# Turning the weighted expert rows of a block tile by tile as each arrives, and only the fourth tile's in the loop that uses them

## The chip, the cores and the metric

The kernel runs on one core of a Trainium2 chip. The metric is device time in microseconds (us), the median of the runs shown. TensorE is written PE, VectorE DVE, ScalarE ACT, GpSimd POOL and the queue that issues loads SP, as in the profile.

## The reference, cut to what matters

Two blocks run one after the other on 512 tokens of width 1024. The first ends in a mixture of experts: each token goes to two of 32 experts, and the weighted sum of their outputs is added to the residual through a gate. The second begins with a projection of that sum, normalised.

```python
# first block, its end
for g in range(N_GROUPS):
    ...
    hid = jax.nn.silu(a) * u * combine[:, g, :, None]
    y = y + jnp.einsum('tef,efd->td', hid, w_down[sl])
...
x = x + gt2[:, None, :] * ffn
return rms_norm(x, g_final)
# second block, its start
proj = jnp.einsum('bsd,de->bse', x, w_in[layer])
```

## The kernel before

**Layout.** Activations are kept with features on the 128 partitions: RA holds the residual as 8 tiles (index k, `KT` = 8) of 128 features by 512 tokens. Each PSUM bank `ps0` to `ps7` holds 128 by 512 numbers. Token tiles have 128 tokens (index t, `TT` = 4).

**Experts.** Each expert has 64 slots, and two experts (a pair p, 0 to 15) share the 128 rows of a tile. The outputs of pairs 0 to 13 are stored in DRAM (`expert_rows`), where rows are ordered by expert and slot. When the last store has landed, POOL issues eight indirect gathers (line 2608), two for each token tile t: the first chosen expert's rows go to `top_rows[0]` (in RC), the second's to `top_rows[1]` (in RG). For each t, ACT scales the first by its weight (`weighted`, line 1597), DVE scales the second and adds (`top_two`, line 2223, semaphore `y_ok`). So RG then holds, with tokens on the partitions, the weighted sum for a token tile.

**The last two pairs.** Pairs 14 and 15 are not stored. Their outputs stay on chip: ACT and DVE split them into a high and a low part (`late_z`, in RH; lines 1603, 1605 and 2231, which read `ps4` and `ps5` and release them through `z_ev`), and PE brings them to their tokens by a product with a 0/1 matrix (`slots_by_token`, in RD, semaphore `late_ok`).

**Feature rows.** `feature_rows(k)` makes the finished expert sum for feature tile k in one bank, `ps[Y_BANKS[k]]`, with `Y_BANKS` = (0, 1, 6, 7, 2, 3, 4, 5): four transposes turn the 128 by 128 blocks of RG for t = 0 to 3 (line 1121), and four matmuls of 512 columns add the late pairs (line 1125). The first call waits for all four token tiles (`y_ok` at `TT`). Then DVE adds the bank to the residual (line 2247, semaphore `yt_full` ahead of it, `x1_ok` behind), ACT makes the high part of the normaliser's input (line 1620) and its square (line 1621), DVE the low part (line 2253, semaphore `x_lo`).

**What follows on PE.** `feature_rows` runs for k = 0, 1, 2. Then `split_two` (lines 708 to 710) computes the first two output tiles of the second block's projection together: for each k it waits for `x_lo` of k and issues six matmuls of 512 columns, and between two k it calls `feature_rows(k + 3)` while there is one. After it come the sums for the norm (line 1136), and the rest of the projection.

**Order.** Every engine runs its own hand-written list in order, and semaphores join them. On DVE the list around the change is: `late_rest` for pair 14, `top_two(0)`, `late_rest` for pair 15, `top_two(1)`, a weight split (`lo`, line 1788), `top_two(2)`, `top_two(3)`, then line 2247 for k = 0, another `lo`, and from there line 2247 for k and line 2253 for k - 1 in turn. On PE, `down` of pair 15 (line 1048) stands directly ahead of the first `feature_rows`.

Of the kernel before, what the change touches and what calls it, by code (L numbers as in the profile page):

```python
# [26 lines left out]
P = 128  # L27
T = 512
TT = T // P
D = 1024  # L30
KT = D // P
# [9 lines left out]
EXP_PAIRS, QUADS = N_EXP // 2, N_EXP // 4  # L41
# [35 lines left out]
def build(nc, xT_d, vec_d, rows_d, pos_d, rel_d, wr_d, wdt_d, pre_d, moe_d, post_d, out_d):  # L77
    ctx = ExitStack()
    with ctx:
        def sb(name, shape, dt=F32):  # L80
            return ctx.enter_context(nc.sbuf_tensor(name, shape, dt))

        def sem(name):
            return ctx.enter_context(nc.semaphore(name))
# [24 lines left out]
        ident = sb("ident", [P, P])  # L109
# [11 lines left out]
        ps = [ctx.enter_context(nc.psum_tensor(f"ps{i}", [P, T], F32)) for i in range(8)]  # L121
# [90 lines left out]
        top_rows = [r.rearrange("p (t d) -> p t d", t=TT) for r in (RCf, RGf)]  # L212
# [30 lines left out]
        late_ok = sem("late_ok")  # L243
# [5 lines left out]
        y_ok = sem("y_ok")  # L249
# [62 lines left out]
        z_ev = sem("z_ev")  # L312
# [121 lines left out]
        Y_BANKS = (0, 1, 6, 7, 2, 3, 4, 5)  # L434
# [22 lines left out]
        def dn_at(p):  # L457

            return LOADS.index((p, 4))
# [45 lines left out]
        def bank(e):  # L505
            if PE_XT <= e < PE_BT:
                return ps[e - PE_XT]
            if PE_YT <= e < PE_ZB:
                return ps[YT_BANKS[e - PE_YT]]
            return ps[(e - PE_Q2) % 4] if PE_Q2 <= e < PE_OT2 else ps[6 + e % 2]  # L510
# [144 lines left out]
        def _(pe):  # L655
            mm = nc.tensor.matmul
# [250 lines left out]
            for i in range(KT):  # L907
# [7 lines left out]
                for s in range(2):  # L915
                    for k in range(4 * s, 4 * s + 4):
# [3 lines left out]
                        out = ps[b + 2 + s][:, :]  # L920
# [24 lines left out]
            for i in range(KT):  # L945
# [7 lines left out]
                t, hf = i // 2, i % 2  # L953
# [8 lines left out]
               stop=True).then_inc(pos_full, 1)  # L962
# [76 lines left out]
            def down(p, at, q=0):  # L1039
                pe.wait_ge(ht_ev, p + 1 + q)  # L1040
                for f in range(2):
                    pe.wait_ge(*moe_landed(at + f, q))
                for hf in range(2):
                    if p:
                        pe.wait_ge(z_ev, 2 * (p - 1) + hf + 1 + q * 2)
                    for f in range(2):
                        for u in range(2):
                            last = mm(ps[4 + hf][u * SLOTS:(u + 1) * SLOTS, :],  # L1048
                                      hidT[:, p % 2, f, u * SLOTS:(u + 1) * SLOTS],
                                      moe_tile(at + f, u, hf), start=(f == 0), stop=(f == 1))  # L1050
                    if hf == 0:
                        last.then_inc(dn_half, 1)
                last.then_inc(moe_used, 2)
# [20 lines left out]
            n_over = pe.value_load(nqi[0:1, 0:1], min_val=1, max_val=MAX_UNITS)  # L1074
# [22 lines left out]
            for u in range(2):  # L1097
                for t in range(TT):
                    mm(ps[6][:, 4 * u:4 * u + 4], OHr[:, 1, t, u * P:(u + 1) * P].bitcast(F32), late_w[:, t, :], start=(t == 0),
                       stop=(t == TT - 1))  # L1100
# [8 lines left out]
            turn_hidden(last_p + 1, n_over)  # L1109
            down(last_p + 1, dn_at(last_p + 1), n_over)  # L1110

            def feature_rows(k):

                out = ps[Y_BANKS[k]]
                if k == 0:
                    pe.wait_ge(y_ok, TT)
                    pe.wait_ge(late_ok, 3)
                if k in (0, 4):
                    pe.wait_ge(z_ev, 2 * EXP_PAIRS - 1 + k // 4 + n_over * 2)
                for t in range(TT):  # L1120
                    mm(out[:, t * P:(t + 1) * P], top_rows[1][:, t, k * P:(k + 1) * P], ident[:, :], start=(t == 0),
                       stop=False, is_transpose=True)
                for u in range(2):
                    for s in range(2):
                        last = mm(out[:, :], late_z[:, u, s, k * P:(k + 1) * P], slots_by_token[:, u, :], start=False,
                                  stop=(u == s == 1))
                last.then_inc(yt_full, 1)
# [3 lines left out]
            for k in range(3):  # L1131
                feature_rows(k)
            split_two(PE_Q2, M_Q2, x2, lambda k: (x_lo, k + 1), lambda k: feature_rows(k + 3) if k + 3 < KT else None)
            pe.wait_ge(sum_ok, 2)
            for a in range(2):
# [35 lines left out]
            for i in range(8):  # L1171
                e = PE_XT + i
                free_bank(e)
                t, hf = i // 2, i % 2
# [54 lines left out]
            for c in range(TT):  # L1229
# [3 lines left out]
                for h in range(SSM_H):  # L1233
                    if h % 4 == 0:
                        pe.wait_ge(mm_ok, 4 * c + h // 4 + 1)
                    last = mm(ps[4 + h // 8][:, (h % 8) * 64:(h % 8) * 64 + 64], decay[:, h, :], xg_tok[:, c, h, :],
                              start=True, stop=True)
# [21 lines left out]
            for i in range(8):  # L1259
                e = PE_YT + i  # L1260
                t, hf = i // 2, i % 2
# [10 lines left out]
            for i in range(KT):  # L1272
# [4 lines left out]
                for last in range(2):  # L1277
# [9 lines left out]
                    out = ps[i % 2] if s else bank(e)  # L1287
# [1477 lines left out]
```

## Time and profile before

| | us |
|---|---|
| median of 3 runs | 1289.07 (1288.01 to 1290.4) |
| the profiled execution | 1283.11 |
| its span, first to last instruction | 1281.3 |
| PE busy, share of the span | 94% |
| mean granted TensorE clock, share of full | 0.979 |

The rows come from one profiled execution. Its time is 5.96 us below the median of the runs shown, and 1.8 us of it lie outside the span. Times of the rows are us from the span's start.
### The profile page before, as it was taken

Reading aid. Unit: us, or ns where it says so; the run is one execution under the profiler, and the core shown is the slowest. Engines: PE = TensorE matmul, PEld = TensorE weight load, DVE = VectorE, ACT = ScalarE, POOL = GpSimd, SP = SyncE. Lnnn points to the kernel's source line nnn. Section 1 sums busy time; section 2 is a strip of 40 time slices with the busy share of each in tenths; the row PEclk is TensorE's granted clock in tenths of the full one; section 3 lists DMA queues with packets and bytes.
Section 4 is the critical chain, followed back from the end, with each engine's and each line's share of the span. In section 5 each row is a group of like instructions: output and inputs, shape, how many; then the busy total and the mean of one; then the engine's idle time right before and its main releaser. Section 6 shows DMA issues by size and latency. Waiting matters only on the chain.

```text
span 1281.3 us, 17052 instructions
## 1 busy us (share of the span) xinstructions
PE 1201.3 (94%) x6666; PEld 863.8 (67%) x6666; DVE 633.3 (49%) x1167; ACT 464.3 (36%) x839; POOL 170.0 (13%) x145
## 2 busy tenths in 40 slices
PE   3899899999999999999999799999999999998995
PEld 0567676778887664455444378897558788777883
DVE  1755467654444454312101465334667666857546
ACT  3324346642222321111111351124665365655314
POOL 1300020000000000000000201600600038612003
PEclk8899999999999999999989899999999999999998
DMA  9565261023337559999999813321002221212301
GB/s 359 217 217 197 97 247 67 2 80 92 96 96 295 193 216 402 412 412 412 411 411 411 328 60 94 93 94 66 2 1 68 97 67 50 66 58 76 97 17 66
DMA packets 59166, 215.91 MB, mean 169 GB/s; under 512 B 4736, under 2 KB 5128, under 8 KB 59088
## 3 DMA queue, kind: packets, MB, share of 16 engines
q1 hardware_dynamic: 53040, 195.71, 41.8%
q10 hardware_dynamic: 3600, 10.21, 2.0%
q0 software_dynamic: 2448, 8.91, 1.9%
q8 instruction: 54, 0.88, 0.3%
q14 instruction: 24, 0.20, 0.0%
HBM read 200.37 MB, written 14.44 MB: 168 GB/s over the span
## 4 chain that ended last, share of the span: by engine, by line
PE 83%; DMA 5%; DVE 4%; issue 4%; ACT 4%; POOL 1%; SPq 0%; ACTq 0%; DVEq 0%; POOLq 0%
PE ps L689 13%; PE ps L691 12%; PE ps L690 12%; PE ps L993 7%; PE ps L975 5%; PE ps L1048 4%; PE ps L817 3%; PE ps L794 3%; PE ps L804 2%; DMA ring<-in_w_pre 2%; PE ps L730 2%; PE ps L732 2%; PE ps L731 2%; PE ps L759 2%; DMA ring<-in_w_moe 2%
## 5 line engine op out<-in xcount | busy, mean ns | idle before, releaser
L1788 DVE TENSOR_TENSOR ring_r<-ring,ring_r 128x1024 fp32r<-128x1024 f32 x115 | 143.6, 1251 | 185.4 <-ACT ring_r L1411 184.7
L1411 ACT ACTIVATE ring_r<-ring 128x1024 fp32r<-128x1024 f32 x116 | 121.4, 1053 | 206.1 <-PE ps L691 166.5
L689 PE MATMUL ps<-RB_r,ring_r 128*128 128x512 f32 x320 | 126.3, 395 | 1.1 <-DVE RH L1832 1.1
L691 PE MATMUL ps<-RB_r,ring_r 128*128 128x512 f32 x320 | 124.6, 389 | 0.0
L689 PE MATMUL ps<-RC_r,ring_r 128*128 128x512 f32 x224 | 90.1, 402 | 1.5 <-DVE ring_r L1788 1.2
L691 PE MATMUL ps<-RC_r,ring_r 128*128 128x512 f32 x224 | 87.3, 390 | 0.0
L690 PE MATMUL ps<-RD_r,ring_r 128*128 128x512 f32 x224 | 87.3, 390 | 0.0
L690 PE MATMUL ps<-RG_r,ring_r 128*128 128x512 f32 x208 | 81.0, 390 | 0.0
L689 PEld LDWEIGHTS ps<-RB_r,ring_r 128*128 128x128 f32 x320 | 60.1, 188 | 16.8 <-issue 4.5
L691 PEld LDWEIGHTS ps<-RB_r,ring_r 128*128 128x128 f32 x320 | 60.1, 188 | 12.6
L2608 POOL DMA_INDIRECT RC<-expert_rows,small x4 | 3.9, 963 | 457.7 <-DMA expert_rows<-RD 456.8
L2087 DVE TENSOR_SCALAR RH<-ps,small 128x256 f32<-128x256 f32 x64 | 28.0, 479 | 72.3 <-PE ps L975 72.1
L975 PE MATMUL ps<-RD_r,RC_r 128*128 128x256 f32 x256 | 61.3, 297 | 1.2 <-DVE RD_r L2067 1.2
L993 PE MATMUL ps<-ring,RH 128*64 128x512 f32 x272 | 61.3, 595 | 0.0
L2174 DVE TENSOR_TENSOR MASK<-RB,ps 128x256 f32<-128x256 f32 (+1 forms) x17 | 7.2, 421 | 105.3 <-ACT RB L1546 99.3
L975 PE MATMUL ps<-RD_r,RG_r 128*128 128x256 f32 x256 | 58.3, 283 | 0.0
L975 PEld LDWEIGHTS ps<-RD_r,RC_r 128*128 128x128 f32 x256 | 48.2, 200 | 12.6 <-issue 12.6
L1546 ACT ACTIVATE RB<-ps 128x256 f32<-128x256 f32 (+1 forms) x17 | 6.5, 384 | 133.2 <-PE ps L993 115.6
L730 PE MATMUL ps<-ring_r,RB_r 128*128 128x256 f32 x192 | 54.5, 284 | 0.2 <-DVE RF L1782 0.2
L732 PE MATMUL ps<-ring_r,RB_r 128*128 128x256 f32 x192 | 54.3, 283 | 0.0
L1424 ACT ACTIVATE SB<-ps,small 128x512 f32<-128x512 f32 (+1 forms) x64 | 40.2, 631 | 33.3 <-issue 17.3
L689 PEld LDWEIGHTS ps<-RC_r,ring_r 128*128 128x128 f32 x224 | 42.0, 188 | 13.4 <-issue 2.2
(496 smaller groups left out, 2652.2 us busy)
## 6 DMA issues: line engine op xcount, KB each, us to landing
ring<-in_w_moe SPq DMA_DIRECT2D x48, 1024.0 KB, 16.0
ring<-in_w_post SPq DMA_DIRECT2D x68, 512.0 KB, 3.6
ring<-in_w_pre SPq DMA_DIRECT2D x48, 512.0 KB, 3.7
ring<-in_w_pre SPq DMA_DIRECT2D x16, 1024.0 KB, 6.9
RE<-in_w_moe SPq DMA_DIRECT2D x16, 1024.0 KB, 14.1
RF<-in_w_moe SPq DMA_DIRECT2D x16, 1024.0 KB, 14.7
PQ<-in_w_moe SPq DMA_DIRECT2D x8, 1024.0 KB, 16.4
RB<-in_w_moe SPq DMA_DIRECT2D x8, 1024.0 KB, 16.7
```

Source lines behind the costliest of these rows:

```text
L689: mm(out, part(m)[:, w], xh(k), start=first and k == 0, stop=False)
L690: mm(out, part(m)[:, w], xl(k), start=False, stop=False)
L691: ins = mm(out, remainder(m)[:, w], xh(k), start=False, stop=last and k == n_k - 1)
L730: mm(out, xh(k)[:, tok], hi_w, start=(k == 0), stop=False)
L732: last = mm(out, xh(k)[:, tok], lo_w, start=False, stop=(k == KT - 1))
L794: mm(ps[2 * (n % 2) + s][:, 0:w], ql(2 * p + s, t), kr(2 * p + s, w), start=True, stop=True).then_inc(s_full, 1)
L975: last = mm(ps[GATHER_BANKS[i]][:, k % 2 * 256:k % 2 * 256 + 256], (h2_hi, h2_lo)[s][:, t, k * P:(k + 1) * P], OHr[:, quad % 2, t, :], sta ...
L993: last = mm(ps[2 + p % 2][u * SLOTS:(u + 1) * SLOTS, :], Xg[:, buf, kk, c:c + SLOTS], moe_tile(at + s, u, k), start=(kk == 0), stop=(kk == ...
L1048: last = mm(ps[4 + hf][u * SLOTS:(u + 1) * SLOTS, :], hidT[:, p % 2, f, u * SLOTS:(u + 1) * SLOTS], moe_tile(at + f, u, hf), start=(f == 0 ...
L1411: A(part(m), tile, ACT.Copy).then_inc(w_hi, 1)
L1424: A(probs(n)[:, s, 0:w], ps[2 * (n % 2) + s][:, 0:w], ACT.Exp, scale=-1.0, bias=nmax(n, s), accum_out=sums(n, s)).then_inc(p_ready, 1)
L1788: v.tensor_tensor(remainder(m), arrival(m)[2], part(m).bitcast(F32), ALU.subtract).then_inc(w_split, 1)
```

## The change

The transposes of token tiles 0 to 2 leave `feature_rows`. They are issued ahead of it, token tile by token tile: for each t, PE waits for `y_ok` at t + 1 and then turns the eight blocks of that tile into the eight banks. The first eight also wait for `late_ok`, and the two that write `ps4` and `ps5` for `z_ev`, which says that DVE has read these banks. `feature_rows(k)` keeps one transpose, that of t = 3, and the four matmuls. No other engine's list is changed, and the number of transposes stays 32.

```diff
+            def turned_rows(t, k):
+
+                mm(ps[Y_BANKS[k]][:, t * P:(t + 1) * P], top_rows[1][:, t, k * P:(k + 1) * P], ident[:, :], start=(t == 0),
+                   stop=False, is_transpose=True)
+
+            pe.wait_ge(late_ok, 3)
+            for t in range(TT - 1):
+                pe.wait_ge(y_ok, t + 1)
+                for k in range(KT):
+                    if t == 0 and Y_BANKS[k] in (4, 5):
+                        pe.wait_ge(z_ev, 2 * EXP_PAIRS - 5 + Y_BANKS[k] + n_over * 2)
+                    turned_rows(t, k)
+
             def feature_rows(k):
 
                 out = ps[Y_BANKS[k]]
                 if k == 0:
                     pe.wait_ge(y_ok, TT)
-                    pe.wait_ge(late_ok, 3)
-                if k in (0, 4):
-                    pe.wait_ge(z_ev, 2 * EXP_PAIRS - 1 + k // 4 + n_over * 2)
-                for t in range(TT):
-                    mm(out[:, t * P:(t + 1) * P], top_rows[1][:, t, k * P:(k + 1) * P], ident[:, :], start=(t == 0),
-                       stop=False, is_transpose=True)
+                turned_rows(TT - 1, k)
```

PE's list before, from the last matmuls of pair 15 to the first of `split_two` (line 1121 is a transpose, 1125 a matmul of the late pairs, 1119 prepares a wait):

```order
L1048 MATMUL ps5<-RF,RINV 64x512 x2
L1119 REGISTER_ALU [waits late_ok,y_ok]
L1121 MATMUL ps0<-ident,RG 128x128 [waits z_ev]
L1121 MATMUL ps0<-ident,RG 128x128 x3
L1125 MATMUL ps0<-RD_r,RH_r 128x512 x4
L1121 MATMUL ps1<-ident,RG 128x128 x4
L1125 MATMUL ps1<-RD_r,RH_r 128x512 x4
L1121 MATMUL ps6<-ident,RG 128x128 x4
L1125 MATMUL ps6<-RD_r,RH_r 128x512 x4
L708 MATMUL ps0<-RB_r,ring_r 128x512 [waits w_split,x_lo,ev1,ev0]
```

One wait for all four token tiles stands ahead of everything, and each bank gets four transposes and four matmuls.

PE's list now, from the same place to the start of the second token tile's turn (line 1114 is the transpose):

```order
L1048 MATMUL ps5<-RF,RINV 64x512 x2
L1114 MATMUL ps0<-ident,RG 128x128 [waits y_ok,late_ok]
L1114 MATMUL ps1<-ident,RG 128x128
L1114 MATMUL ps6<-ident,RG 128x128
L1114 MATMUL ps7<-ident,RG 128x128
L1114 MATMUL ps2<-ident,RG 128x128
L1114 MATMUL ps3<-ident,RG 128x128
L1122 REGISTER_ALU
L1114 MATMUL ps4<-ident,RG 128x128 [waits z_ev]
L1122 REGISTER_ALU
L1114 MATMUL ps5<-ident,RG 128x128 [waits z_ev]
L1114 MATMUL ps0<-ident,RG 128x128 [waits y_ok]
```

Eight transposes, one for each bank, now stand behind the first token tile's wait; eight more follow behind the second's and eight behind the third's.

PE's list now, from the end of the third tile's turn to the first matmul of `split_two` (line 1133 is the old 1125):

```order
L1114 MATMUL ps5<-ident,RG 128x128
L1114 MATMUL ps0<-ident,RG 128x128 [waits y_ok]
L1133 MATMUL ps0<-RD_r,RH_r 128x512 x4
L1114 MATMUL ps1<-ident,RG 128x128
L1133 MATMUL ps1<-RD_r,RH_r 128x512 x4
L1114 MATMUL ps6<-ident,RG 128x128
L1133 MATMUL ps6<-RD_r,RH_r 128x512 x4
L708 MATMUL ps0<-RB_r,ring_r 128x512 [waits w_split,x_lo,ev1,ev0]
```

Behind the fourth tile's wait, one transpose in place of four stands ahead of each bank's matmuls.

Inside `split_two`, PE's list before, around one call of `feature_rows`:

```order
L710 MATMUL ps1<-RB_r,ring_r 128x512
L1121 MATMUL ps7<-ident,RG 128x128 x4
L1125 MATMUL ps7<-RD_r,RH_r 128x512 x4
L708 MATMUL ps0<-RB_r,ring_r 128x512 [waits x_lo]
L709 MATMUL ps0<-RF_r,ring_r 128x512
```

And now:

```order
L710 MATMUL ps1<-RB_r,ring_r 128x512
L1114 MATMUL ps7<-ident,RG 128x128
L1133 MATMUL ps7<-RD_r,RH_r 128x512 x4
L708 MATMUL ps0<-RB_r,ring_r 128x512 [waits x_lo]
L709 MATMUL ps0<-RF_r,ring_r 128x512
```

Three transposes are gone from each of the five calls inside `split_two`.

## Rows read from the trace of the kernel before

**Rows 1.** The page: shares of the span in the chain that ended last, by engine.
```profile
PE 83%; DMA 5%; DVE 4%; issue 4%; ACT 4%; POOL 1%; SPq 0%; ACTq 0%; DVEq 0%; POOLq 0%
```

**Rows 2.** The chain that ended last, 700 to 775: start, us, what.
```profile
721.68 6.25 DMA RG<-expert_rows,small
...
729.19 1.30 DVE RG L2223
...
751.41 0.76 DVE RA L2247
```

**Rows 3.** Waits, 715 to 765: who waited for whom, us, times, longest.
```profile
PE ps L1121 <- DVE RG L2223: 7.7, 1, 7.7
```

**Rows 4.** Timeline of PE: start, us, instruction, count, idle before it and releaser.
```profile
721.88 1.03 PE L1048 MATMUL ps<-RF,RINV 128*64 128x512 f32 x4
730.61 1.11 PE L1121 MATMUL ps<-ident,RG 128*128 128x128 f32 x4 [7.70 <-DVE RG L2223]
731.37 2.05 PE L1125 MATMUL ps<-RD_r,RH_r 128*128 128x512 f32 x4
733.22 1.05 PE L1121 MATMUL ps<-ident,RG 128*128 128x128 f32 x4
...
735.63 0.60 PE L1121 MATMUL ps<-ident,RG 128*128 128x128 f32 x4
...
737.39 0.47 PE L708 MATMUL ps<-RB_r,ring_r 128*128 128x512 f32 x1 [0.23 <-DVE RF_r L2253]
...
738.85 0.60 PE L1121 MATMUL ps<-ident,RG 128*128 128x128 f32 x4
739.21 1.18 PE L1125 MATMUL ps<-RD_r,RH_r 128*128 128x512 f32 x4
740.22 0.39 PE L708 MATMUL ps<-RB_r,ring_r 128*128 128x512 f32 x1
...
751.21 0.39 PE L708 MATMUL ps<-RB_r,ring_r 128*128 128x512 f32 x1
```

**Rows 5.** Timeline of DVE, the same columns.
```profile
721.02 1.28 DVE L2223 SCALAR_TENSOR_TENSOR RG<-RG,small,RC 128x1024 f32<-128x1024 f32 x1 [1.38 <-ACT RC L1597]
...
723.68 0.75 DVE L2231 SCALAR_TENSOR_TENSOR RH_r<-ps,small,RH_r 128x512 fp32r<-128x512 f32 x1 [0.71 <-ACT RH_r L1605]
724.78 1.28 DVE L2223 SCALAR_TENSOR_TENSOR RG<-RG,small,RC 128x1024 f32<-128x1024 f32 x1 [0.35 <-ACT RC L1597]
725.98 1.22 DVE L1788 TENSOR_TENSOR ring_r<-ring,ring_r 128x1024 fp32r<-128x1024 f32 x1
727.12 1.28 DVE L2223 SCALAR_TENSOR_TENSOR RG<-RG,small,RC 128x1024 f32<-128x1024 f32 x1
...
733.46 0.75 DVE L2247 SCALAR_TENSOR_TENSOR RA<-ps,small,RA 128x512 f32<-128x512 f32 x1 [2.98 <-PE ps L1125]
...
735.83 0.75 DVE L2247 SCALAR_TENSOR_TENSOR RA<-ps,small,RA 128x512 f32<-128x512 f32 x1 [0.48 <-PE ps L1125]
736.50 0.74 DVE L2253 SCALAR_TENSOR_TENSOR RF_r<-RA,vec,RB_r 128x512 fp32r<-128x512 f32 x1
```

**Rows 6.** Busy us of PE, PEld, DVE, ACT, POOL by stretch; then the granted clock.
```profile
445.60:452.20 6.60, 3.94 (x24) 2.52 (x24) 5.79 (x26) 6.60 (x13) 0.00 (x0) 1.00 0.90 358
644.40:650.00 5.60, 5.60 (x52) 5.58 (x50) 0.00 (x0) 0.60 (x1) 0.00 (x0) 1.00 1.03 415
650.20:652.80 2.60, 2.60 (x14) 2.60 (x14) 0.00 (x0) 0.00 (x0) 0.00 (x0) 0.50 1.03 422
722.90:725.10 2.20, 0.01 (x1) 0.00 (x0) 1.14 (x3) 2.15 (x3) 0.22 (x1) 1.00 1.02 397
730.70:735.30 4.60, 4.60 (x15) 3.87 (x16) 1.84 (x2) 1.05 (x2) 0.00 (x0) 0.50 0.97 377
```

**Rows 7.** Timeline of PE, 440 to 459: one of six like groups of transposes.
```profile
449.14 0.66 PE L955 MATMUL ps<-ident,RB 128*128 128x128 f32 x4 [0.50 <-ACT RG L1537]
```

**Rows 8.** Line 1121's matmuls: ns min/median/max, first and last start.
```profile
L1121 PE MATMUL ps<-ident,RG x32: 270/272/469, 730.6 to 750.2; 128*128 128x128 f32 x32
```

## The prediction

> **What bounds the kernel now.** First comes the chain of work that ended last: PE carries 83% of it [rows 1]. So PE's pauses, and the work put ahead of what the next stage needs, are where time can be won. The waits around the end of the experts show one large pause of PE: 7.7 us, until DVE has finished the fourth token tile of weighted rows [rows 3]. The chain there runs from the last gather (issued at 721.68, landed 6.25 us later) over ACT to DVE's `top_two(3)`, which ends at 729.19 + 1.30 = 730.49, and PE starts at 730.61 [rows 2, 4]. The change touches nothing in that chain, so 730.61 stays the time at which the fourth tile can be turned. The question is what lies behind it.
>
> PE's timeline shows that [rows 4]. PE finished pair 15 at 721.88 + 1.03 = 722.91. The first `feature_rows` takes 733.22 - 730.61 = 2.61 us and the second 735.63 - 733.22 = 2.41, since the granted clock there is at 1.2 GHz: it was still at 2.4 GHz up to 725.1 with PE idle, and was at 1.2 GHz from 730.7 to 735.3 with PE always busy [rows 6]. One call inside `split_two`, at 2.4 GHz, takes 740.22 - 738.85 = 1.37 us. `split_two` starts at 737.39, and its sixth step (k = 5, the first without a `feature_rows` behind it) at 751.21. Five steps in 13.82 us are 2.76 each, back to back on PE.
>
> DVE's timeline shows what `split_two` waits for at its start [rows 5]. Line 2247 for k = 0 begins at 733.46, 0.04 after the last matmul of the first bank (731.37 + 2.05 = 733.42). Line 2247 for k = 1 begins at 735.83, having waited 0.48 us for PE's second bank; line 2253 for k = 0 follows from 736.50 to 737.24, and PE goes on 0.15 later. So before the change the second bank, made at half clock, sets this start.
>
> **The change, part by part.** *The 24 moved transposes.* Each costs one step of PE: four have a duration of 0.60 together and 0.27 for the last one [rows 4, 8], so (0.60 - 0.27) / 3 = 0.11 us at 2.4 GHz; at 1.2 GHz twice that, 0.21 (the group at 733.22 with 1.05 in all bears it out). Eight take 0.9 or 1.7 us. The first token tile is ready at 721.02 + 1.28 = 722.30, before PE is free at 722.9. The last of its eight waits for DVE to have read `ps5`, 723.68 + 0.75 = 724.43. The second tile is ready at 726.06, the third at 728.40 [rows 5]. So PE turns them at about 722.9 to 724.6, 726.2 to 727.1 (at most 727.9), and 728.5 to 729.4 (at most 730.25 plus the last one's result). Even at half clock the third turn ends 0.3 us ahead of 730.61. PE's former idle time covers all 24; without that cover they would cost 2.6 us. What is queued behind the new waits is only more of the same and `feature_rows`, which waited for the later `y_ok` anyway, so no one waits longer. The preparatory register work, a few instructions, lies there too. DMA issues are not moved, and no queue of SP or POOL is passed.
>
> *The loop.* Each of the five calls in `split_two` loses three transposes, 3 x 0.11 = 0.33 us: together 1.6 us. PE has no pause in these steps, and the next candidate does not bind: for a step, DVE needs line 2247 and line 2253, 736.50 - 735.83 = 0.67 and 0.74, and then 0.15, so 1.6 us after the bank is out, against a new step of 2.43. From the last bank on (line 2247 for k = 7, at 751.41 [rows 2]) everything follows that bank and moves with it.
>
> *The start of the loop.* Here DVE has a fixed series behind the first bank: 0.04, line 2247 (0.67), the weight split (725.98 to 727.12 between starts, 1.14), line 2247 for k = 1 (0.67), line 2253 (0.74), 0.15: 3.41 us, if the second bank no longer lags. At 2.4 GHz the first bank is out at 730.61 + (1.37 - 0.33) + 0.17 (the duration 1.18 at 739.21 ends 0.17 after the next start) = 731.82, and `split_two` starts at 735.23: 2.2 us earlier than 737.39. At 1.2 GHz the first bank takes 2.61 - 0.64 = 1.97, and is out 0.20 later, at 732.78; `split_two` starts at 736.19, or 736.3 if all three banks run at half clock and the second one lags again: 1.2 or 1.1 us earlier. PE then pauses ahead of `split_two` (from 733.7 at the earliest), a new wait in place of the one removed, on DVE's series.
>
> *The sum.* With full clock 2.2 + 1.6 = 3.8 us; with half clock 1.2 + 1.6 = 2.8. The half clock of the kernel before may end sooner in another execution. Had its second bank been at full clock, `split_two` would have started at 733.42 + 3.41 = 736.83, 0.6 before 737.39. So the gain is bounded by 3.8 and 2.2.
>
> **Which clock.** The trace has stretches on both sides. From 445.6 to 452.2 PE does nothing but transposes of the same shape, four in 0.66 us with 0.50 us of idle time ahead of each four, and the clock stays at 2.4 GHz [rows 6, 7]. From 644.4 to 650.0 it runs narrow matmuls (64 columns, line 1003) without any pause, and yet the clock is at 1.2 GHz from 650.2 [rows 6]: being busy is not enough. The new turns are thinner than the first stretch: 0.9 us of transposes in the 2.3 us or more between two tiles, with pauses of 1.2 to 1.5 us. They are denser than the 2.2 us of idle time after which the clock still stood at 2.4 [rows 6]. I hold a fall during the second or third pause, with the first bank at half clock, for a little likelier than none.
>
> The Trainium skill says in "TensorE: Matmul & The Clock Gate", section "Part 4: PE-mode transpose", that transposes do not count as PE-busy for the clock gate. The stretch at 445.6 speaks against this rule [rows 6, 7]. By it all three first banks would run at half clock, which is the case of 736.3 above.
>
> **The rivals.**
> 1. *Full clock throughout.* For it: the transposes at 445.6. Against it: longer pauses. 1289.07 - 3.8 = 1285.3.
> 2. *Transposes don't hold the clock at all*, the fall comes where it came, and half clock covers the first three banks: 1.1 + 1.6 = 2.7, and less where the kernel before would have been luckier; I take 2.4: 1286.7.
> 3. *Only the loop gains.* If something else holds `split_two` at 737.39 (DVE and ACT slowed while transfers land, 377 GB/s from 730.7 to 735.3 [rows 6], or the series longer than its parts), 1.6 remain: 1287.5.
> 4. *The gain is absorbed later* by a transfer or by POOL. Against it: in the chain PE leads, DMA has 5% [rows 1]. About 1289.
> 5. *Slower: the clock falls in the loop.* The new pause ahead of `split_two`, up to 1.5 us, follows 8 us of thin work, and if the clock falls there, the loop itself runs at 1.2 GHz. Each us at half clock costs 0.5. It eats the best gain, 3.8, from 7.6 us of half clock on. In the loop 10 us would give -3.8 + 5.0 = +1.2: 1290.3. Against it: ahead of the pause stand three banks of wide matmuls, and the same kind of pause of some us at the experts' other waits left most of the span at full clock (0.979 on the mean).
> 6. *The change doesn't do what it says*: a turn is held up so long that it runs past 730.61. There are 0.3 us of slack at half clock; a miss costs as much as it is late, some tenths. It is inside the range.
>
> **How the numbers follow.** The profiled execution should go from 1283.11 to 1280.3 (span 1281.3 to 1278.5). It lies 5.96 below the median; I carry that over unchanged. The forecast is the half clock at the first bank: 1289.07 - 2.8 = 1286.3, chance 0.37. Full clock 0.30, rival 2 0.14, rival 3 0.08, rival 4 0.06, rival 5 0.04, and 0.01 for anything else. The bounds 3.8 and 2.2 give 1285.3 to 1286.9. The three runs of before spread over 2.4 us, so a median may be off by about 1: 1284.4 to 1287.9. That takes in rival 3 too and leaves out rivals 4 and 5 and some of the tails.
>
> A measurement of this kernel can tell about 0.2%, 2.6 us, from no change. Full clock is over that (0.26 of its 0.30), the forecast lies on its edge (0.22 of 0.37), rival 2 mostly below (0.05 of 0.14). With a little of the rest: faster 0.54, within 0.2% 0.42, slower 0.04.
>
> **What would show each step.** The first transpose of the fourth tile still starts at about 730.6 on PE. The 24 others stand between 722.9 and 730.3. The first bank takes 1.0 us (full clock) or 2.0 (half). The first matmul of line 708 starts at 735.2 or 736.2 and waits for line 2253, and from its start to the sixth step it is 12.2 us in place of 13.8. Line 2247 for k = 7 begins at 747.6 to 748.6. The rest of the span keeps its length within some tenths. It would be wrong if the granted clock is at 0.50 inside the loop, if 730.61 moves, or if the steps stay at 2.76.

## The result, and the profile after

| | before | after |
|---|---|---|
| median of 13 runs, us | 1288.01 (1281.95 to 1290.40) | 1281.92 (1278.98 to 1288.07) |
| ratio, 95% interval | | 0.9967 (0.9951 to 0.9983) |
| span of the profiled execution | 1281.3 | 1278.9 |
| mean granted TensorE clock | 0.979 | 0.985 |

The change makes the kernel faster by 0.33%, about 4.2 us, with an interval from 2.2 to 6.3. The means of the same runs differ by 4.4 us, the medians by 6.1, since the one median lies above its mean and the other below. The forecast gain of 2.8 us lies in the interval, but the time of 1281.92 lies 2.5 us under the lower end of the range. These are two different things, and the sections below take them apart.

PE's timeline after the change, with start, duration, instruction, count, and the idle time before it (line 1114 is a transpose, 1133 a matmul of the late pairs, 1144 the sums for the norm):

```profile
722.14 0.98 PE L1114 MATMUL ps<-ident,RG 128*128 128x128 f32 x7
723.78 0.33 PE L1114 MATMUL ps<-ident,RG 128*128 128x128 f32 x1 [0.66 <-DVE RH_r L2239]
725.42 1.09 PE L1114 MATMUL ps<-ident,RG 128*128 128x128 f32 x8 [1.31 <-DVE RG L2231]
728.57 1.97 PE L1114 MATMUL ps<-ident,RG 128*128 128x128 f32 x8 [2.06 <-DVE RG L2231]
731.06 0.47 PE L1114 MATMUL ps<-ident,RG 128*128 128x128 f32 x1 [0.52 <-DVE RG L2231]
731.18 2.05 PE L1133 MATMUL ps<-RD_r,RH_r 128*128 128x512 f32 x4
733.04 0.41 PE L1114 MATMUL ps<-ident,RG 128*128 128x128 f32 x1
733.10 2.06 PE L1133 MATMUL ps<-RD_r,RH_r 128*128 128x512 f32 x4
...
736.75 0.47 PE L708 MATMUL ps<-RB_r,ring_r 128*128 128x512 f32 x1 [0.43 <-DVE RF_r L2261]
...
738.20 0.27 PE L1114 MATMUL ps<-ident,RG 128*128 128x128 f32 x1
...
739.24 0.39 PE L708 MATMUL ps<-RB_r,ring_r 128*128 128x512 f32 x1
...
748.90 0.39 PE L708 MATMUL ps<-RB_r,ring_r 128*128 128x512 f32 x1
...
755.00 1.96 PE L1144 MATMUL ps<-RC,ones 128*128 128x512 f32 x4 [1.40 <-DVE RC L2266]
```

It answers to [rows 4]. The one pause of 7.70 us is now four, and the 24 transposes stand in them. One transpose in place of four stands ahead of each bank's matmuls. `split_two` starts 736.75 - 731.06 = 5.69 us behind the fourth tile's first transpose (before 737.39 - 730.61 = 6.78), and its sixth step 748.90 - 736.75 = 12.15 us later (before 13.82). From the fourth tile's first transpose to the sums for the norm it is 755.00 - 731.06 = 23.94 us; before, where line 1136 starts at 757.31, it is 757.31 - 730.61 = 26.70. I call this the stretch: it is 2.76 us shorter. It is a better yardstick than the whole time, as will be seen.

The chain that ended last still runs over the last gather and the fourth tile (start, us, what), answering to [rows 2]:

```profile
721.00 7.45 DMA RG<-expert_rows,small
728.47 1.16 ACT RC L1605
729.72 1.30 DVE RG L2231
731.06 0.47 PE ps L1114
```

The gather took 7.45 us in this execution, 6.25 in the one before, so the fourth tile comes at 731.06 although the gathers started 0.7 us sooner. That is the spread of the gather and not the change: in a2, the unchanged kernel profiled again, it took 7.42 us. Behind the stretch the rest of the span is as long as before: 1278.9 - 755.0 = 523.9 against 1281.3 - 757.3 = 524.0.

DVE's series at the start of the loop, the same columns:

```profile
733.28 0.75 DVE L2255 SCALAR_TENSOR_TENSOR RA<-ps,small,RA 128x512 f32<-128x512 f32 x1 [2.28 <-PE ps L1133]
733.95 1.22 DVE L1796 TENSOR_TENSOR ring_r<-ring,ring_r 128x1024 fp32r<-128x1024 f32 x1
735.20 0.75 DVE L2255 SCALAR_TENSOR_TENSOR RA<-ps,small,RA 128x512 f32<-128x512 f32 x1
735.86 0.74 DVE L2261 SCALAR_TENSOR_TENSOR RF_r<-RA,vec,RB_r 128x512 fp32r<-128x512 f32 x1
```

The second bank's addition, at 735.20, starts 0.04 us behind that bank (its matmuls end at 733.10 + 2.06 = 735.16). The weight split (line 1796) would have let it start at 733.95 + 1.14 = 735.09, by the step from start to start that the prediction took for it. So both are nearly equal here, the bank a little later.

The granted clock by stretch (busy us of PE, PEld, DVE, ACT, POOL, then the clock, the busy share of the DMA engines and GB/s):

```profile
725.40:726.50 1.10, 1.08 (x8) 0.85 (x8) 1.10 (x1) 0.52 (x1) 0.00 (x0) 1.00 0.71 290
728.50:730.40 1.90, 1.83 (x8) 1.57 (x8) 0.70 (x2) 1.90 (x2) 0.00 (x0) 0.50 0.32 80
731.10:735.20 4.10, 4.10 (x12) 3.11 (x13) 1.89 (x3) 1.14 (x2) 0.00 (x0) 0.50 1.01 410
735.50:736.30 0.80, 0.80 (x4) 0.35 (x2) 0.80 (x2) 0.32 (x1) 0.00 (x0) 1.00 1.05 430
736.80:748.80 12.00, 12.00 (x55) 9.69 (x56) 6.77 (x10) 6.65 (x11) 0.00 (x0) 1.00 0.09 36
```

The clock outlived the first two tiles' transposes and was at 1.2 GHz when the third tile's came, behind a pause of 2.06 us. The first two banks were made at half clock, as forecast.

### The profile page after: what moved, and what is told of

It reads as the page before. It is cut to its first block, busy times and chain, and to the rows that moved or that the text cites. A ratio compares the mean times of both kernels' runs of the same rounds, so it can differ in the third digit from the quotient of the medians.

```text
span 1278.9 us, 17052 instructions
## 1 busy us (share of the span) xinstructions
PE 1201.4 (94%) x6666; PEld 863.0 (67%) x6666; DVE 632.8 (49%) x1167; ACT 464.4 (36%) x839; POOL 169.1 (13%) x145
## 4 chain that ended last, share of the span: by engine, by line
PE 82%; DMA 5%; ACT 4%; DVE 4%; issue 4%; POOL 1%; SPq 0%; ACTq 0%; DVEq 0%; POOLq 0%
PE ps L689 13%; PE ps L690 12%; PE ps L691 12%; PE ps L993 7%; PE ps L975 4%; PE ps L1048 4%; PE ps L817 3%; PE ps L794 3%; PE ps L804 2%; DMA ring<-in_w_pre 2%; PE ps L730 2%; PE ps L732 2%; PE ps L731 2%; PE ps L759 2%; DMA ring<-in_w_moe 2%
```

## The experiments

Fourteen profiles of ten different kernels, each with its stretch and parts, in us, from one profiled execution each. "Start" is from the fourth tile's first transpose to the first matmul of `split_two`, "loop" from there to its sixth step, both as worked out above; in b2 the first of all transposes stands in for the fourth tile's, as all wait for that tile.

| kernel | start | loop | stretch | ratio to before (95%) |
|---|---|---|---|---|
| before (first profile) | 6.78 | 13.82 | 26.70 | |
| a2 before again | 6.63 | 13.81 | 26.54 | 0.9995 (0.9981 to 1.0010) |
| changed (first profile) | 5.69 | 12.15 | 23.94 | 0.9967 (0.9951 to 0.9983) |
| a1 changed again | 5.58 | 12.18 | 23.86 | 0.9962 (0.9946 to 0.9977) |
| b4 changed, third | 5.26 | 12.18 | 23.54 | 0.9982 (0.9965 to 0.9999) |
| a3 loop's banks only | 6.32 | 12.19 | 24.61 | 0.9984 (0.9969 to 0.9999) |
| b1 first three banks only | 5.66 | 13.81 | 25.58 | 0.9976 (0.9959 to 0.9993) |
| b2 all turns late | 10.11 | 12.13 | 28.35 | 1.0011 (0.9996 to 1.0026) |
| a4 clock kept | 4.65 | 12.17 | 22.92 | 0.9974 (0.9961 to 0.9987) |
| c1 before, clock kept | 4.98 | 13.84 | 24.93 | 1.0018 (0.9997 to 1.0039) |
| c2 before, transposes in the pause | 6.20 | 13.83 | 26.13 | one execution, no comparison |
| c3 early split only | 5.71 | 12.14 | 23.95 | one execution, no comparison |
| b3 clock kept, early split | 3.89 | 12.18 | 22.18 | 0.9960 (0.9942 to 0.9978) |
| c4 the same again | 3.89 | 12.18 | 22.17 | 0.9968 (0.9950 to 0.9986) |

### How large is it: the changed kernel and the old one again (a1, a2, b4)

No edit. What was expected of a1:

> The changed kernel once more. Two theories on the size. Theory S (the change is worth what its own stretch shows): from the first transpose of the fourth token tile to the sums for the norm (line 1144) the two profiled executions took 26.70 us before and 23.94 us after, 2.8 less, and nothing else moves, so that the ratio to the kernel before is about 0.9978 and the 6 us between the two medians is mostly the spread of the runs. Theory M (it is worth more outside that stretch): a ratio of 0.9965 or less again, and some other stretch of the profile shorter by 2 to 3 us, in every profile of it. In both the stretch takes 23.9 us here if the clock is at 1.2 GHz for the first three banks and about 23.0 if it is at 2.4.

Of a2:

> The kernel before against itself. Theory S: a ratio of 1 within its interval, and the interval tells how small a difference such a comparison can show; the execution times spread over 5 us or more on their own. Theory M: the same ratio of 1, but a spread of 2 us or less, so that 4 us between two kernels could not be spread. The stretch from the fourth tile's first transpose to the sums for the norm should be 26.7 us, or about 26.1 where the clock comes back sooner.

Of b4:

> The changed kernel a third time, for the size: its two comparisons gave 0.9967 and 0.9962, its own stretch 2.7 to 2.8 us (0.9978), and the kernel before against itself 0.9995. Theory S (spread): the three together come nearer 0.9975, and the profile shows the stretch of 23.9 us again, with the time ahead of the gathers and behind the sums for the norm within their spread of some us in either kernel. Theory M (more elsewhere): 0.9965 or less a third time.

The stretches were 23.86 as expected, 23.54 in b4, 0.4 less than expected, and 26.54 for the old kernel. The twelve times of a2 alone lie 6.2 us apart (1282.58 to 1288.80), where Theory M had said 2 or less. The whole times did not decide so cleanly. The ratios 0.9962 and 0.9982 lie on either side of the first, 0.9967, and by means the three comparisons give 4.4, 4.2 and 2.9 us. All executions of the kernel before and of its copy, 118, have a mean of 1286.2 us with a standard deviation of 2.5; the 37 of the changed kernel 1282.7 with 2.6. That is 3.6 us less, give or take 0.9. The mean stretch is 2.84 us shorter, (26.70 + 26.54) / 2 less (23.94 + 23.86 + 23.54) / 3, and lies inside. So the larger of the two theories is not needed, but it is not excluded either: 0.7 us are left that no stretch of the profiles shows as belonging to the change.

The third profile also shows how much the clock's timing alone moves the start. Its windows:

```profile
725.40:732.00 6.60, 5.18 (x20) 4.19 (x21) 3.81 (x4) 3.25 (x3) 0.00 (x0) 0.50 0.58 202
732.30:736.00 3.70, 2.40 (x12) 1.59 (x11) 3.33 (x5) 2.00 (x4) 0.00 (x0) 1.00 1.01 412
```

And its PE timeline:

```profile
730.76 0.47 PE L1114 MATMUL ps<-ident,RG 128*128 128x128 f32 x1 [0.51 <-DVE RG L2231]
730.89 1.74 PE L1133 MATMUL ps<-RD_r,RH_r 128*128 128x512 f32 x4
732.47 0.27 PE L1114 MATMUL ps<-ident,RG 128*128 128x128 f32 x1
...
736.02 0.47 PE L708 MATMUL ps<-RB_r,ring_r 128*128 128x512 f32 x1 [1.31 <-DVE RF_r L2261]
```

Here the clock fell one tile earlier, ahead of the second tile's transposes, and came back between 732.0 and 732.3, just before the second bank. The start is 5.26, and PE waits 1.31 us for DVE's series: the second bank no longer sets it.

### Half of the change at a time (a3, b1)

```diff
             pe.wait_ge(late_ok, 3)
             for t in range(TT - 1):
                 pe.wait_ge(y_ok, t + 1)
-                for k in range(KT):
+                for k in EARLY:
...
             def feature_rows(k):
...
-                turned_rows(TT - 1, k)
+                for t in range(0 if k not in EARLY else TT - 1, TT):
+                    turned_rows(t, k)
```

`EARLY` is `range(3, KT)` in a3 and `range(3)` in b1.

> Half of the change: only the five banks used inside the loop of split_two are turned ahead (15 transposes), the first three banks keep four transposes each behind the fourth tile's wait. By the working of the prediction the loop's five steps lose 1.6 us and the start stays: the stretch 26.7 becomes 25.1, the start of split_two stays 6.8 us behind the first transpose of the fourth tile, the first to sixth step take 12.2 us. If the rival holds that DVE's series alone sets the start, the start is also earlier here by up to 1 us, since the clock was kept up by the early transposes. Ratio about 0.9987.

> The other half of the change: only the first three banks are turned ahead (9 transposes); the five in the loop keep four transposes each. By the sum of the prediction the start of split_two comes about 1.1 us sooner (5.6 to 5.7 us behind the fourth tile's first transpose in place of 6.6 to 6.8) and the loop keeps 13.8 us, so that the stretch from the fourth tile's first transpose to the sums for the norm takes 25.5 us against 26.5 to 26.7 before. If the halves are not additive (loop only gave 24.6, of which 12.2 in the loop and 6.3 at the start), the start here differs from 5.6.

The loop came as expected in both: it takes 12.19 us where its banks are turned early and 13.81 where they are not, 1.62 for 15 transposes, 0.11 each. The start falls to 5.66 in b1. In a3 it did not stay: it is 6.32, 0.3 to 0.5 less than in the kernel before, without any change to the first three banks, and the stretch is 24.61 where 25.1 was expected. That is part of what the rival expected. The clock in a3:

```profile
733.00:736.20 3.20, 3.20 (x12) 2.71 (x12) 0.82 (x2) 0.03 (x1) 0.00 (x0) 0.50 1.00 401
736.40:738.00 1.60, 1.60 (x11) 1.34 (x10) 1.58 (x3) 1.01 (x2) 0.00 (x0) 1.00 1.02 420
```

It came back at 736.3, during the second bank's matmuls, 3.8 us behind the fourth tile's first transpose (at 732.52). In the first profile of before it took 4.8 us, in a2 4.5. So the earlier start goes with an earlier return of the clock; whether the 15 early transposes brought that return about, or chance did, one profile can't tell.

### Without the cover (b2)

```diff
             for t in range(TT - 1):
-                pe.wait_ge(y_ok, t + 1)
+                pe.wait_ge(y_ok, TT)
```

> The changed kernel with the one wait moved up: all 24 transposes of tiles 0 to 2 stand behind the wait for the fourth tile, so that no idle time covers them, and the loop still has one transpose for each bank. If the cover is what makes the change worth anything, the start loses 24 transposes at 0.11 to 0.21 us, less the nine it saves in the first three banks: split_two begins 9.3 to 10.5 us behind the first transpose in place of 5.6, the loop still takes 12.2, and the stretch is 27.7 to 28.9 us, 1 to 2 us more than before the change. The rival (order by token tile, one bank after the other, is itself faster) would give 26 or less.

PE's timeline, then the clock, in b2:

```profile
737.21 5.56 PE L1114 MATMUL ps<-ident,RG 128*128 128x128 f32 x25 [9.86 <-DVE RG L2231]
...
747.32 0.47 PE L708 MATMUL ps<-RB_r,ring_r 128*128 128x512 f32 x1 [1.31 <-DVE RF_r L2261]
...
765.56 1.95 PE L1144 MATMUL ps<-RC,ones 128*128 128x512 f32 x4 [1.40 <-DVE RC L2266]
...
742.60:743.10 0.50, 0.50 (x3) 0.40 (x3) 0.00 (x0) 0.00 (x0) 0.00 (x0) 0.50 1.07 434
743.20:744.00 0.80, 0.80 (x5) 0.63 (x5) 0.03 (x1) 0.00 (x0) 0.00 (x0) 1.00 0.97 399
```

The same instructions in the same order, with only the waits moved, cost 28.35 us: 4.4 more than the changed kernel and 1.7 more than before, by the first profiles. The whole time is no better than before (ratio 1.0011, with 1 in its interval). So the new order by itself gains nothing: what the change is worth comes from PE's idle time while the tiles came. The prediction had 2.6 us for the 24 transposes without that cover, at full clock; they ran at 1.2 GHz, and it was 4.4.

### The clock by itself (a4, c1, c2)

In a4, matmuls of zeros fill the pauses of the changed kernel. They add zero to one bank.

```diff
+            def fill(n):
+
+                for _ in range(n):
+                    mm(ps[0][0:SLOTS, 0:P], zeros[:, :], ident[:, :], start=False, stop=False)
+
...
                     turned_rows(t, k)
+                fill((6, 8, 6)[t])
```

> The changed kernel with 20 extra small matmuls of zeros (128x64 weights, 128 columns) in PE's three pauses between the token tiles: 6 behind the first tile's transposes, 8 behind the second's, 6 behind the third's. They add zero to one bank. If the clock is what costs the first banks their time, it stays at 2.4 GHz here, the first bank takes 1.0 us in place of 1.9, split_two starts 4.6 us behind the fourth tile's first transpose in place of 5.7, and the stretch to the sums for the norm is about 22.9 us in place of 23.9; ratio to the kernel before about 0.9970 by theory S. If DVE's series or the transfers set the start, the clock changes and the start does not. A cost would show as the second, third or fourth tile's first transpose standing later than 0.1 us behind DVE's end.

Line 1121 is the fill here, 1115 a transpose, 709 the first matmul of `split_two`:

```profile
736.01 1.52 PE L1121 MATMUL ps<-ident,zeros 128*64 128x128 f32 x12
737.47 0.33 PE L1115 MATMUL ps<-ident,RG 128*128 128x128 f32 x1
...
742.12 0.47 PE L709 MATMUL ps<-RB_r,ring_r 128*128 128x512 f32 x1 [1.31 <-DVE RF_r L2268]
```

The clock stood at 1.00 from 722 to 753, the start is 4.65 as expected, and the stretch 22.92. The fourth tile's transpose starts 0.1 us behind DVE, so the fill didn't hold it up. PE now waits 1.31 us for DVE's series. So half clock costs the changed kernel 1.0 us in its first profile and 0.6 in its third, where the clock came back early. The whole time could not show it: the ratio is 0.9974, between the three of the changed kernel.

In c1, a fill of the same matmuls of zeros stands in the kernel before, 54 calls long, ahead of the wait for the fourth tile. It overwrites bank 0, which is not yet in use, in place of adding to it.

> The kernel before with 54 small matmuls of zeros in PE's pause ahead of the fourth token tile (5.9 us of its 7.7), and nothing of the change. It measures the clock's share by itself. If the clock is the cause of the slow first banks, split_two starts at DVE's series behind a first bank at 2.4 GHz with four transposes: 1.37 + 0.17 + 3.41 = 4.95 us behind the fourth tile's first transpose in place of 6.6 to 6.8; the loop keeps 13.8 and the stretch takes 24.8 us. Together with the 1.0 us that keeping the clock gave on top of the change it shows what either does alone: 1.7 to 1.9 for the clock, 2.7 for the change, 3.8 for both.

Line 1116 is the fill here, 1130 a transpose:

```profile
723.43 11.95 PE L1116 MATMUL ps<-ident,zeros 128*64 128x128 f32 x108
735.32 0.66 PE L1130 MATMUL ps<-ident,RG 128*128 128x128 f32 x4
...
740.30 0.47 PE L709 MATMUL ps<-RB_r,ring_r 128*128 128x512 f32 x1 [0.65 <-DVE RF_r L2262]
```

From the first transpose on, the start is 4.98 and the stretch 24.93, as worked out for full clock. By that stretch the clock alone is worth 1.6 to 1.8 us to the kernel before, and the change gives 2.0 on top of it, in place of the 2.8 that it gives at half clock.

In c2 the fill is 54 true transposes of a constant matrix, one instruction each.

```diff
+                    mm(ps[0][:, 0:P], upper[:, :], ident[:, :], start=True, stop=True, is_transpose=True)
```

> The same, but the 54 instructions are transposes (128x128, float32, of a constant matrix by the identity) of the same step time. If transposes do not count for the clock gate, as the Trainium skill says, the clock falls during them or at 2 to 5 us behind the last matmul, and the stretch is 26.5 to 26.7 us as in the kernel before. If they count like matmuls, the clock is at 2.4 GHz through the pause and the first banks, and the stretch takes 24.8 us.

```profile
727.40:733.30 5.90, 5.90 (x56) 5.86 (x54) 5.00 (x6) 3.83 (x4) 0.41 (x1) 1.00 0.84 334
733.60:735.60 2.00, 0.00 (x0) 0.00 (x0) 0.80 (x2) 1.66 (x2) 0.00 (x0) 1.00 0.40 57
735.80:736.50 0.70, 0.00 (x0) 0.00 (x0) 0.67 (x1) 0.23 (x1) 0.00 (x0) 1.00 0.71 252
736.60:739.80 3.20, 3.19 (x11) 2.71 (x12) 0.34 (x1) 0.00 (x0) 0.00 (x0) 0.50 0.96 373
```

The stretch, 26.13 us, did not answer the question, since the fourth tile came 3.0 us behind the last of these transposes and the clock fell just as it came. The clock did. It stayed at 2.4 GHz until 736.5, 9 us behind the last ordinary matmul (727.5) and 2.9 us behind the end of the last of the transposes, which fill the first 5.9 us. In the kernel before, without them, it fell 2.3 us behind the last matmul, and in a2 3.0 us. So these transposes held the clock. The Trainium skill says in "TensorE: Matmul & The Clock Gate", section "Part 4: PE-mode transpose", that the full clock does not engage for transposes, as they don't count as busy time in the same way. This trace, and the stretch at 445.6 [rows 6], speak against it for float32 blocks of 128 by 128. So does b2: there the clock came back between 743.1 and 743.2, behind 5.2 us of nothing but transposes and only 0.7 us of other matmuls (line 1133, from 742.42).

### The weight split out of DVE's series (c3, b3, c4)

```diff
             weighted(2)
+            hi(M_Q2 + 1)
             weighted(3)
-            hi(M_Q2 + 1)
...
             top_two(2)
+            lo(M_Q2 + 1)
             top_two(3)
...
-                if k == 0:
-                    lo(M_Q2 + 1)
                 if k:
```

c3 is this on the changed kernel; b3 and c4 are this with the fill of a4.

> The changed kernel with the weight split moved ahead of the fourth tile, without the zero matmuls. With the first banks at 1.2 GHz the second bank (out at 3.9 us) takes the place of the split in setting the start of split_two: it starts at 5.5 us, about as in the changed kernel (5.3 to 5.7), and the stretch takes 23.7. If the split alone set it, the start would be at 4.5.

DVE's timeline in c3:

```profile
732.81 0.75 DVE L2256 SCALAR_TENSOR_TENSOR RA<-ps,small,RA 128x512 f32<-128x512 f32 x1 [2.28 <-PE ps L1133]
734.73 0.75 DVE L2256 SCALAR_TENSOR_TENSOR RA<-ps,small,RA 128x512 f32<-128x512 f32 x1 [1.17 <-PE ps L1133]
735.40 0.74 DVE L2260 SCALAR_TENSOR_TENSOR RF_r<-RA,vec,RB_r 128x512 fp32r<-128x512 f32 x1
```

With the split gone, DVE waits 1.17 us for the second bank: a wait took the place of the work removed. The start is 5.71, 0.2 more than expected and the same as in the first profile of the changed kernel (5.69). At half clock the second bank sets the start.

> The changed kernel with the zero matmuls in the pauses and, besides, the weight split of the second projection tile moved ahead of the fourth token tile on ACT and DVE (behind the third tile's work on each), out of DVE's series between the first and the second bank. At 2.4 GHz the series then has 0.04 + 0.67 + 0.74 + 0.15 us behind the second bank, which is out 2.25 us behind the fourth tile's first transpose: split_two starts at 3.85 us in place of 4.65 and the stretch takes 22.1 us. The price is on DVE and ACT ahead of the fourth tile: DVE was idle there for 0.8 to 1.2 us and the split takes 1.2, so the fourth tile may come up to 0.4 us later. Against the changed kernel 1.4 to 1.8 us better in all, against the kernel before 4.2 to 4.6: ratio about 0.9966.

> Zero matmuls and early split on the changed kernel, once more, for the size against the kernel before (its first comparison gave 0.996): the stretch takes 22.2 us, 4.4 less than before, by which the ratio is 0.9966.

PE's timeline in b3:

```profile
736.55 0.33 PE L1115 MATMUL ps<-ident,RG 128*128 128x128 f32 x1
...
740.44 0.47 PE L709 MATMUL ps<-RB_r,ring_r 128*128 128x512 f32 x1 [0.56 <-DVE RF_r L2267]
```

At full clock the split does count: 3.89 in place of 4.65, and 22.2 us for the stretch in both runs, 4.4 less than before. Against the mean of the three profiles of the changed kernel, 23.8, the early split alone is worth nothing, the fill alone 0.9, and both together 1.6. The price named for the early split did not come: DVE takes up the fourth tile 0.1 us behind ACT in b3 and c4, as in the changed kernel. In whole time the 24 executions have a mean of 1281.4, 1.3 less than the changed kernel, give or take 1.3. This version has the shortest stretch that I measured; by the whole time its lead over the changed kernel is not clear of the noise.

## Why the prediction was right or wrong

**The steps of the gain held.** The fourth tile is turned less than 0.1 us behind DVE in all three profiles of the changed kernel. That it starts at 731.06 and not 730.61 in the first of them, one of the prediction's signs of being wrong, is the slower gather. The 24 transposes lie in the idle time, the last of them 0.5 us ahead of the fourth tile. By the first profiles the start gained 1.1 us (forecast 1.1 to 1.2 at half clock), the loop 1.67 (forecast 1.6), the stretch 2.76 (forecast 2.8). Three profiles average 2.84.

**The clock** fell in the second pause between tiles in the first profile and in a1, and already in the first pause in b4, where the prediction had named the second or third. The first bank was at half clock each time, which was the case forecast; how much of the next two was, differed, and moved the start from 5.7 to 5.3. The level of the clock in a given execution was a choice between near chances, not a step that was worked out: the pause ahead of the third tile was 2.06 us, where 1.2 to 1.5 had been forecast. Rival 1 (full clock throughout) did not happen by itself; made by force in a4 it gave the 3.8 us that the sum had for it. Rival 2 has nearly the same time as the forecast (2.4 to 2.7 against 2.8 us), so no time could tell them apart. The rule behind it, that transposes do not count, fell in c2; and in the first profile the clock outlived two tiles' transposes. In b4, though, it fell at 725.3, about where it fell in the kernel before (725.2).

**Rivals 3 to 6** did not come. The start gained too, the loop runs at 2.4 GHz from 736.8 to 748.8, the third tile's turn ended in time, and the rest of the span keeps its length.

**The step that failed** was the base: "The three runs of before spread over 2.4 us, so a median may be off by about 1". The kernel before has executions from 1280.8 to 1290.8 us. The three that I had, 1288.01 to 1290.4, all come from its upper half, and their median of 1289.07 lies 2.8 us above the mean of 118. The profiled execution, 1283.11, came from the lower part, and I saw the gap of 5.96 us between the two, carried it over unchanged, and didn't ask what it said of the spread. With the mean of 1286.2 as base the same sum gives 1283.4; the changed kernel's mean is 1282.7. So the 4.35 us between the forecast of 1286.27 and the measured 1281.92 have three parts. The base makes 2.84. By the means of all executions the gain is 0.76 larger than 2.8, which is within the noise. And the median of these 13 runs lies 0.75 below the mean of 37. The base alone puts the time at 1283.4, below the range's lower end of 1284.4. Two numbers of one kernel that lie 6 us apart are a measure of its spread, and the range should have held it.

**The size** of the whole is 2.2 to 6.3 us by the first comparison and 2.6 to 4.5 by all executions. The term of 2.8 lies in both, near the lower edge.

## What to carry to other kernels

Work whose input arrives in pieces can be done piece by piece in an engine's idle time even if it is the engine that bounds the kernel. What it saves is read from the work it takes off the path behind the last piece, and b2 shows that the cover, not the order, is what counts. Before a wait is attacked, ask what ends just behind it: the weight split was worth nothing until the second bank came sooner, and both together more than their sum. Where the effect is a few parts in a thousand, judge by a stretch between two named instructions; here it repeats within 0.4 us for one kernel, while whole times scatter over 10.

## What the runs showed of the hardware that was not expected

**The spread of the whole time goes by steps, and goes with falls of the clock far from the change.** From the first matmul of the experts (line 993) to the first gather, the 14 profiles fall into three groups: 248.4 to 248.7 us (3 of them), 250.3 to 250.9 (5), and 252.2 to 252.7 (6). The mean clock from 640 to 680, a stretch that takes in narrow matmuls of 64 columns (line 1003, from 644.4 to 652.7 in the kernel before), is 0.91, 0.87 and 0.83 in them, without exception. Ahead of that, the experts' first matmul starts at 461.2 to 461.9 us in the three profiles where the clock stays at 1.00 from 450 to 462, and at 463.6 to 466.7 in the other eleven. The three are the first profile of the changed kernel, b4 and c3. None is of the kernel before, but a1 is not among them either; whether the change has a hand in it stays open, and the 0.7 us above with it. The kernel before, first profile:

```profile
450.00:462.00 12.00, 9.88 (x66) 9.33 (x67) 10.36 (x22) 5.10 (x9) 0.00 (x0) 0.86 0.37 134
640.00:680.00 40.00, 36.83 (x180) 20.48 (x180) 5.47 (x11) 4.29 (x9) 0.00 (x0) 0.91 1.02 411
```

The changed kernel, first profile:

```profile
450.00:462.00 12.00, 10.30 (x82) 9.64 (x83) 11.10 (x21) 3.47 (x6) 0.00 (x0) 1.00 0.29 89
640.00:680.00 40.00, 37.30 (x172) 21.11 (x170) 3.47 (x8) 3.91 (x8) 0.00 (x0) 0.87 1.03 412
```

The changed kernel again (a1):

```profile
640.00:680.00 40.00, 36.83 (x153) 18.72 (x153) 3.78 (x7) 3.91 (x8) 0.00 (x0) 0.83 1.02 405
1150.00:1200.00 50.00, 46.72 (x201) 37.07 (x200) 37.36 (x43) 26.13 (x36) 7.38 (x4) 1.00 0.29 85
```

Behind the stretch it is the same: 522.3 to 522.6 us where the clock stays at 1.00 from 1150 to 1200 (3 profiles), 523.6 to 524.0 where it falls there once (9), and 525.1 to 525.5 where it also falls near 887 to 893 (2). The code in these places is the same in all the kernels. That time and clock go together is read from the rows; no run here tested it by keeping the clock up there.

